# First modulation split between TensorE and VectorE, folds moved behind the first gates, and gate vectors turned in blocks

### What is the reference?

```python
for l in range(DEPTH):                      # DEPTH = 2
    shift, scale, gate = split(silu(cond) @ w_ada[l] + b_ada[l], 3)
    h = rmsnorm(x, norm_pre[l]) * (1 + scale) + shift
    if l % 2 == 0:                          # layer 0
        q_lat, kv_lat, k_pe, gate_a, pool_in, gate_b = split(h @ w_in, SPLITS_AB)
        q   = rmsnorm(q_lat, q_norm) @ w_uq
        ckv = rmsnorm(kv_lat, kv_norm)
        o_a = mla_attend(...)               # latent attention, 4 heads, 4352 keys
        o_b = multiscale_pool(pool_in, w_pool) * pool_scale
        out = concat(o_a * silu(gate_a), o_b * silu(gate_b)) @ w_out
    else:                                   # layer 1: gated MLP over chunks of 128
        out = mixer_c(h)
    x = x + gate * rmsnorm(out, norm_post[l])
```

### What does the change do?

- The scale third of the first modulation stays on TensorE (8 pieces). The shift third comes transposed and is computed by VectorE: one multiply with accumulation for each piece and each of the two conditions, against SiLU(cond) broadcast over the partitions (`sc0`). All 16 pieces have buffers of their own, so their loads are issued without waiting; the small loads and the x of block 0 are issued by ScalarE.
- The transposes of block 0 come ahead of the turning of the row, and their evacuation (`evac1`) behind it.
- In block 0 the first two gate stages come ahead of the folds. ScalarE evacuates the fold of the pooling weights; `pool_scale` is applied later, in the pooling evacuation, by a form with a per-partition scalar and two instructions instead of one. The loads of the first half of `W_g` are issued ahead of those of `W_pool` and `W_piT`.
- SiLU(cond) is stored to DRAM as one run from `sc0`; the post-norm gates are transposed by VectorE in 32x32 blocks and stored in runs of 32 elements.

```diff
@@ -26,7 +26,7 @@
 N_CACHED = (S_T + PAST) // 128
 N_KEYS = N_CACHED + P_SEQ * P_T // 128
 ARENA, ARENA_END = 16512, 229344
-S_SLOTS = (1, 2)
+S_SLOTS = (0, 1)
 
 
 def block(b):
@@ -65,17 +65,22 @@
         for p in range(2):
             stage("trans1", {"t": 1}, slot=True, p=p, **block(b))
 
+    def gates1(B):
+        for p in range(2):
+            stage("gate", {"g": 1}, slot=True, p=p, p_sl=(), **B)
+
     def pooled(b, u_sl, sb_sl):
         for p in range(2):
             stage("pool", {"p": 1}, slot=True, p=p, u_sl=u_sl[2 * b:2 * b + (3 if b + 1 < N_SB else 2)], g_sl=sb_sl[2 * b:2 * b + 2], **block(b))
 
     stage("setup")
     rot[0] = 2
-    stage("ada0", {"ada": 16}, slot=True)
+    stage("ada0", slot=True)
     norm1(0)
-    stage("ada0row", slot=True)
+    trans1(0)
     stage("ada0fin", slot=True)
-    trans1(0)
+    for sl, v in spots("trans1", 2):
+        stage("evac1", sl=sl, sn=v - 1, p=int((sl, v) == spots("trans1", 1)[0]), **block(0))
     u_sl, sb_sl = [], []
     for b in range(N_BLOCKS):
         B = block(b)
@@ -84,6 +89,7 @@
         for p in range(2):
             stage("k", {"rs": 1, "sq": 4, "kd": 1}, slot=True, p=p, t_sl=t_sl, **B)
         if b == 0:
+            gates1(B)
             stage("foldq", slot=True)
             for p in range(4):
                 stage("foldu", slot=True, p=p)
@@ -92,8 +98,8 @@
         u_sl = spots("u", 2 * N_BLOCKS)
         if b + 1 < N_BLOCKS:
             norm1(b + 1)
-        for p in range(2):
-            stage("gate", {"g": 1}, slot=True, p=p, p_sl=(), **B)
+        if b:
+            gates1(B)
         stage("qt", {"qt": 1}, slot=True, **B)
         if b == 0:
             stage("cache", slot=True)
@@ -311,7 +317,9 @@
     cckv = din("cckv", [PAST, 128])
     ckpe = din("ckpe", [PAST, 64])
     condT = din("condT", [128, 8, 2])
-    w_ada0 = din("w_ada0", [D, 2 * D])
+    w_ada0s = din("w_ada0s", [D, D])
+    w_ada0b = din("w_ada0b", [8, 128, D])
+    cond = din("cond", [2, D])
     w_ada1 = din("w_ada1", [32, 128, D])
     b_ada0 = din("b_ada0", [128, 2, 8])
     b_ada1 = din("b_ada1", [128, 4, 8])
...
@@ -416,11 +426,11 @@
         sa = at("sa", [128, 2, 4, 512], F32)
         sb = at("sb", [128, 4, 512], F32)
         where[0] = stage0
-        ada_f = at("ada_f", [128, 8, D], F32)
+        ada_f0 = at("ada_f0", [128, 8, D], F32)
         where[0] = stage0 + 36864
         temps = where[0]
         where[0] = phase1 + 40960
-        ada_r = at("ada_r", [128, 2 * D], F32)
+        ada_r = at("ada_r", [128, D], F32)
         where[0] = temps
         qb = at("qb", [128, 2, 6, 512], BF16)
         mixb = at("mixb", [128, 2, 4, 512], BF16)
@@ -433,8 +443,17 @@
         W_pool = at("W_pool", [128, 4, 128], BF16)
         W_uqT = at("W_uqT", [128, 4, 256], BF16)
         W_ukT = at("W_ukT", [128, 4, 128], BF16)
-        psc_bc = at("psc_bc", [128, 512], F32)
         W_pef = at("W_pef", [128, 2, 4, 128], F32)
+
+        where[0] = end1 - 8192
+        sc0 = at("sc0", [128, 2, D], F32)
+        where[0] = phase1 + 16384
+        ada_f1 = at("ada_f1", [128, 4, D], F32)
+        where[0] = phase1 + 32768 + 8192 + 8192 + 7168
+        ada_f2 = at("ada_f2", [128, 4, D], F32)
+        ada_j0 = at("ada_j0", [128, 2, D], BF16)
+        ada_p = [ada_f2[:, 0], ada_f2[:, 1], ada_f1[:, 0], ada_f1[:, 1]] + [ada_f0[:, 2 * i] for i in range(4)]
+        ada_d = [ada_f2[:, 2], ada_f2[:, 3], ada_f1[:, 2], ada_f1[:, 3]] + [ada_f0[:, 2 * i + 1] for i in range(4)]
 
         where[0] = phase1
         q2 = at("q2", [128, 2, 6, 512], BF16)
...
@@ -550,32 +570,21 @@
                 k = a["k"]
                 if k == "setup":
                     e.dma_start(out=condc[:], in_=condT[:]).then_inc(cond_in, 16)
+                    e.dma_start(out=sc0[:].rearrange("p j c -> p (j c)"), in_=cond.rearrange("j c -> (j c)").unsqueeze(0).partition_broadcast(128)).then_inc(cond_in, 16)
                 elif k == "ada0":
-                    for i in range(16):
-                        if i == 8:
-                            for dst, src in ((badac0, b_ada0), (badac1, b_ada1), (nprec, npre_c), (npostc, npost_c),
-                                         (qnc, qnorm_c), (lngc, ln_gc), (lnbc, ln_bc), (id2, id2_d)):
-                                e.dma_start(out=dst[:], in_=src[:]).then_inc(small_in, 16)
-                            e.dma_start(out=kvn_bc[:], in_=kvn.partition_broadcast(128)).then_inc(small_in, 16)
-                            for t in range(4):
-                                e.dma_start(out=x1[:, t, :], in_=rows(0, t, 1, "x")[:, 0, :]).then_inc(x_in[0], 16)
-                        if i >= 8:
-                            e.wait_ge(ada_done, i - 7)
-                        e.dma_start(out=ada_f[:, i % 8, :],
-                                    in_=w_ada0[(i // 2) * 128:(i // 2 + 1) * 128, (i % 2) * D:(i % 2 + 1) * D]).then_inc(ada_in[i % 8], 16)
+                    for i in range(8):
+                        e.dma_start(out=ada_p[i], in_=w_ada0s[i * 128:(i + 1) * 128, :]).then_inc(adap_in[i], 16)
+                        e.dma_start(out=ada_d[i], in_=w_ada0b[i]).then_inc(adad_in[i], 16)
+                    e.wait_ge(sct_ok, 3)
+                    e.dma_start(out=sc_d.rearrange("j c -> (j c)").unsqueeze(0), in_=sc0[0:1].rearrange("p j c -> p (j c)")).then_inc(sc_out, 16)
                     e.dma_start(out=W_pef[:], in_=w_qpe[:]).then_inc(pef_in, 16)
-                    e.dma_start(out=psc_bc[:], in_=pscale.partition_broadcast(128)).then_inc(pef_in, 16)
                     e.dma_start(out=ropeK[:], in_=rope_k[0:512].rearrange("(t p) c -> p t c", p=128)).then_inc(ropeK_in, 16)
                     e.dma_start(out=ropeT[:], in_=rope_t[:, :, 0:512]).then_inc(ropeT_in, 16)
                     e.wait_ge(foldu_in, 32)
-                    e.wait_ge(wga_in, 128)
                     for t in range(4):
                         e.dma_start(out=x1[:, 4 + t, :], in_=rows(1, t, 1, "x")[:, 0, :]).then_inc(x_in[1], 16)
                 elif k == "prefetch1":
                     b = a["b"]
-                    if b == 3:
-                        for j in range(2):
-                            e.dma_start(out=sc_d[j].rearrange("(c p) -> p c", p=128), in_=scT[:, :, j], allow_slow_non_contiguous=True).then_inc(sc_out, 16)
                     if b + 2 < N_BLOCKS:
                         e.wait_ge(xn_ok, 4 * (b + 1))
                         for t in range(4):
@@ -615,7 +624,7 @@
                         e.wait_ge(free[sl], v)
                     b = N_BLOCKS - 1
                     e.dma_start(out=mix_d[b, :, 4:8, :], in_=mixb[:, b % 2]).then_inc(mixb_out[b % 2], 16)
-                    e.wait_ge(sc_out, 32)
+                    e.wait_ge(sc_out, 16)
                     e.dma_start(out=bs_bc[:], in_=b_s.partition_broadcast(128)).then_inc(scb_in, 16)
                     for j in range(2):
                         e.dma_start(out=sc_bc[:, j, :], in_=sc_d[j:j + 1, :].partition_broadcast(128)).then_inc(scb_in, 16)
@@ -640,10 +649,10 @@
                         e.wait_ge(adad_ok, a["adad"] + 2)
                         e.dma_start(out=ada_s[:, i % 4, :], in_=w_ada1[i]).then_inc(adas_in[i % 4], 16)
                 elif k == "ada1fin":
-                    e.wait_ge(gp_ok, 1)
-                    for l in range(2):
-                        for j in range(2):
-                            e.dma_start(out=gp_d[l, j].rearrange("(c p) -> p c", p=128), in_=gPc[:, l, j, :], allow_slow_non_contiguous=True).then_inc(gp_out, 16)
+                    e.wait_ge(gp_ok, 2)
+                    gp_v = gp_d.rearrange("l j (c q i) -> q (l j c) i", q=4, i=32)
+                    for i in range(4):
+                        e.dma_start(out=gp_v[i], in_=gPt[32 * i:32 * i + 32, :]).then_inc(gp_out, 16)
                     e.wait_ge(gp_out, 64)
                     e.dma_start(out=gateP0[:], in_=gp_d[0, 0:1].partition_broadcast(128)).then_inc(gp_in[0], 16)
                     e.wait_ge(mixb_out[0], 16)
@@ -696,22 +705,21 @@
 
             for a in plan:
                 k = a["k"]
-                if "sl" in a and k != "pv":
+                if "sl" in a and k not in ("pv", "evac1"):
                     S, Sb, done = SL[a["sl"]], SLb[a["sl"]], full[a["sl"]]
                     if a["sn"]:
                         e.wait_ge(free[a["sl"]], a["sn"])
                 if k == "ada0":
                     e.wait_ge(sct_ok, 1)
-                    for i in range(16):
-                        e.wait_ge(ada_in[i % 8], 16 * (i // 8 + 1))
+                    for i in range(8):
+                        e.wait_ge(adap_in[i], 16)
                         for c in range(2):
-                            ins = e.matmul(SL[2 + i % 2][0:2, c * 512:(c + 1) * 512], scT[:, i // 2, :],
-                                           ada_f[:, i % 8, c * 512:(c + 1) * 512], start=i < 2, stop=i >= 14)
-                        ins.then_inc(ada_done if i < 14 else full[2 + i % 2])
```

(92 more changed lines are left out.)

### What does the profiler show before the change?

How to read it: one execution, slowest core, us unless ns; L and a number is a source line. 1 busy time by engine, 2 the same in 40 slices (tenths; PEclk the granted TensorE clock), 3 DMA queues, 4 the chain that set the end, 5 groups by cost and what they waited for, 6 DMA issues and landing times.

```text
span 1914.4 us, 35066 instructions; the slowest of 8 cores (1903.4 to 1914.4 us)
## 1 busy us (share of the span) xinstructions
PE 1821.6 (95%) x12973; PEld 947.3 (49%) x12973; DVE 888.0 (46%) x1393; ACT 1012.5 (53%) x1425; POOL 262.6 (14%) x444
## 2 busy tenths in 40 slices
PE   4799999999999999989999998999999999999997
PEld 0345455555555555545555554444444444444443
DVE  0334544431333333321111115767767777777775
ACT  1144455447777777767777775434434334344342
POOL 1301110100000200000000002213213223133130
PEclk8799999999999999989999999999999999999998
DMA  9923643324131594161110003022021131130111
GB/s 256 201 102 143 135 163 144 128 72 124 45 106 46 146 194 125 45 65 64 51 51 2 12 2 110 18 93 94 18 110 67 45 111 56 56 121 34 67 45 45
DMA packets 59653, 168.02 MB, mean 88 GB/s; under 512 B 14560, under 2 KB 23392, under 8 KB 56032
## 3 DMA queue, kind: packets, MB, share of 16 engines
q1 hardware_dynamic: 50608, 149.85, 24.3%
q0 software_dynamic: 8880, 15.93, 5.3%
HBM read 134.74 MB, written 46.95 MB: 95 GB/s over the span
## 4 chain that ended last, share of the span: by engine, by line
PE 82%; DVE 5%; ACT 3%; issue 3%; POOL 2%; SPq 1%; DMA 1%; another core or an unknown queue 1%; DVEq 0%; ACTq 0%; POOLq 0%
PE ps L693 43%; PE ps L843 13%; PE ps L857 13%; PE ps L840 8%; DVE sb_z L1315 1%; POOL sb_epsd L1325 1%; POOL sb_rstd L1327 1%; ACT sb_hT L968 1%; ACT sb_junk L947 1%; PE ps L823 1%; DMA sb_ada_f<-w_ada 1%; PE ps L927 1%; PE ps L708 1%; DVE sb_h1T L1261 1%; DVE sb_z L1248 1%
## 5 line engine op out<-in xcount | busy, mean ns | idle before, releaser
L1000 ACT ACTIVATE sb_PT<-ps 128x1024 bf16<-128x1024 f32 x552 | 536.5, 1021 | 171.5 <-PE ps L840 159.9
L843 PE MATMUL ps<-sb_q,sb_ckvT 128*128 128x512 bf16 x1088 | 328.5, 384 | 8.8 <-ACT sb_PT L1000 7.2
L857 PEld LDWEIGHTS ps<-sb_ckv_aug,sb_PT 128*128 128x128 bf16 x4416 | 277.3, 98 | 78.2 <-issue 15.6
L857 PE MATMUL ps<-sb_ckv_aug,sb_PT 128*128 128x129 bf16 x4416 | 306.0, 221 | 5.3 <-DVE sb_Oc L1180 2.8
L693 PE MATMUL ps<-sb_h1T,sb_W_inc 128*128 128x512 bf16 x1280 | 282.8, 379 | 0.0
L1325 POOL TENSOR_SCALAR sb_epsd<-sb_ms 128x1 f32<-128x1 f32 (+1 forms) x150 | 65.9, 439 | 1210.1 <-ACT sb_junk L947 1208.3
L1180 DVE COPY sb_Oc<-ps 128x387 f32<-128x387 f32 (+1 forms) x60 | 27.2, 509 | 379.8 <-PE ps L857 379.8
L693 PEld LDWEIGHTS ps<-sb_h1T,sb_W_inc 128*128 128x128 bf16 x1280 | 124.0, 98 | 143.9
L947 ACT ACTIVATE sb_junk<-ps 128x1024 bf16<-128x1024 f32 (+2 forms) x160 | 106.8, 674 | 166.2 <-PE ps L693 166.2
L840 PE MATMUL ps<-sb_q,sb_kpeT 64*128 64x512 bf16 x1088 | 165.9, 382 | 0.0
L693 PE MATMUL ps<-sb_W_inc,sb_h1T 128*128 128x512 bf16 x640 | 141.9, 382 | 11.6 <-DVE sb_z L1315 8.4
(11 more groups left out here) (149 smaller groups left out, 2013.8 us busy)
## 6 DMA issues: line engine op xcount, KB each, us to landing
sb_x<-xs SPq DMA_DIRECT2D x32, 512.0 KB, 9.0
sb_ada_s<-w_ada SPq DMA_DIRECT2D x32, 512.0 KB, 5.5
sb_ada_f<-w_ada SPq DMA_DIRECT2D x16, 512.0 KB, 16.6
sa_d<-sb_sa SPq DMA_DIRECT2D x8, 1024.0 KB, 5.1
sb_sa<-sa_d SPq DMA_DIRECT2D x8, 1024.0 KB, 7.6
sb_x3a<-xs SPq DMA_DIRECT2D x16, 512.0 KB, 6.9
sb_x3b<-xs SPq DMA_DIRECT2D x16, 512.0 KB, 6.9
ys<-sb_x3a SPq DMA_DIRECT2D x16, 512.0 KB, 3.4
```

Source lines behind the costliest of these rows:

```text
L843: ins = e.matmul(out, ckvT[:, j * 128:(j + 1) * 128], q_[:, h0 + h, p0:p0 + w], start=not rope_first, stop=rope_first)
L857: ins = e.matmul(O_acc(n0 + n_), P_[:, c:c + 128], ckv_aug[:, j, 0:129], start=new and (n0 + n_) % 3 == 0, stop=(a["end"] or not a["sample ...
L1000: e.activation(out=PT[:, a["f"] % 4], in_=SL[a["sl"]][:], func=AF.Exp, scale=SM_SCALE).then_inc(free[a["sl"]])
```

### How long did it take before?

| | before |
|---|---|
| median of 3 runs | 1917.66 us (1915.34 to 1923.34) |
| the profiled execution's own time | 1915.46 us |
| span of its slowest core (core 5) | 1914.4 us |
| TensorE busy in the span | 1821.6 us (95%) |
| VectorE busy | 888.0 us (46%) |
| ScalarE busy | 1012.5 us (53%) |
| GpSimd busy | 262.6 us (14%) |
| chain that ended last | TensorE 82%, VectorE 5%, ScalarE 3%, issue 3% |

### What was expected?

Loads were taken to bound 10 to 50 us, then a TensorE chain up to 94.88. Gains of 13 us before the key projection and about 7 from the gates gave 1917.7 - 20 = 1898 us, between 1889 and 1911.

### What happened to the run time?

Change in run time: -0.86%.

The changed kernel takes 1900.81 us (median of 4 runs, 1899.32 to 1902.26) against 1918.35 us before (4 runs, 1915.34 to 1923.34): ratio 0.9914, 95% interval 0.9896 to 0.9933, so 0.7 to 1.0% faster. The span of the slowest core fell from 1914.4 to 1899.5 us in the profiled executions.

What follows compares the result with a forecast made beforehand.

Steps and rivals of the forecast that it cites:

- the gate stores lie far from any wait: Stores of the post-norm gates: nothing was said to wait near them, so the forecast sum gave them no term.
- past that TensorE hardly pauses: After the start: TensorE busy 20.00 of 20 us from 100 us on, so time gained earlier is kept.
- 13 us forecast up to the key projection: Start of block 0: the key projection should begin near 60 us instead of 73.31, 13 us gained.
- the last modulation load stays near 50 us: Loads at the start: bytes stay about the same, 1 MB of broadcast condition added, so the last load's time holds.
- the transposes run before the modulation is done: Start of block 0: the transposes no longer follow the modulation; part of the 13 us gained before the key projection.
- TensorE mostly waits: First 95 us: TensorE mostly idle, behind full DMA engines from 10 to 50 us, then behind a chain of its own.
- The gates in the wait: Between 82.28 and 94.88 us: 32 gate matmuls fill TensorE's wait, about 7 us gained if their weights have landed.
- The gain reaches the end nearly whole: From 100 us to the end: TensorE hardly pauses, so nearly all of the 20 us gained at the start remains.
- VectorE's modulation passes: Start: VectorE gets 16 passes of 1.22 us, 19.5 us in all, mostly under the loads.
- The strongest way to the other side: Rival: loads bound up to 95 us, gate and fold weights late, time 1921 us; within 0.5% was given 0.11.

### Why the prediction's time was right and its reasons were not

The prediction gave 1898 us and the kernel took 1900.81, a gain of 17.5 us where 20 were forecast. It put all of that gain into the start. Nearly all of it came from the one part that it dismissed, so that the time came out right is luck: a gain of about 20 us that mostly failed to come was replaced by one that was not forecast.

**Main cause: the stores of the post-norm gates.** The step that failed was "the gate stores lie far from any wait", which put them at nothing. It is so that nobody needs their result for 300 us (they have landed by 855 us, and VectorE first reads a gate vector at 1155). But the 4,096 single 4-byte elements, sent in the middle of the attention phase, hold up ScalarE and TensorE: before, TensorE was busy 18.69 us of the 25 from 825 to 850 us, at granted clock 0.80, and after 24.90 at 1.00. With the new stores (128 runs of 32 elements) alone in the old kernel the ratio was 0.9914, the same as the whole change; with the old stores put back into the changed kernel it was 1.0002 (0.9989 to 1.0015). With the new stores alone, attention fell from 702.7 to 709.1 us, depending on the core, to 694.2 to 694.3 on every core. A second step failed with the first: "past that TensorE hardly pauses" was read from one stretch, 100 to 120 us, and the same trace held the 18.69 of 25 us.

The Trainium skill (DMA: Bandwidth & Descriptors, section Specifications) says that transfers below 512 B are done as read-modify-write and miss the line rate. The trace agrees that they are slow: 4 KB took 23.6 us to land as single elements, with four such stores under way, and 1.4 us in 128-byte runs. Those runs are below 512 B too, so this rule does not tell the two apart, and no run here shows the read-modify-write itself. What cost time here was not the slow store but the engines standing still beside it.

**Why 17 us and not 10 to 12.** Between the profiled executions the median core gains 10 us in attention with the whole change and 11.5 with the stores alone. The timed runs gain more, and on the median core as well as on the slowest: with the stores alone the median core's span fell from 1915.85 to 1899.45 us, by 16.4, and the slowest core's from 1920.3 to 1903.1. So it is not that the slowest core loses more than the others. The loss differs from one execution to the next: with the old stores put back attention took 711.25 us at the median, 17.0 above the 694.25 without single elements, and in the profiled execution of the kernel before 705.75. That execution was a short one (median core 1909.8 us), which fits a small loss there; no trace of its longer runs shows it.

**The start: 13 us forecast up to the key projection, at most 4 measured.** Two steps failed. First, the trace read was that of the slowest core, whose key projection began at 73.31 us, the last of the eight; their median was 67.65 before and 68.15 after. (Three further profiles with the old start have 69.6 to 71.35, one with the new start 68.55.) Even on that core it came only 4.1 us earlier, because of the second: "the last modulation load stays near 50 us" was about right (TensorE's last chunk began at 53.42 us), but the other end of the start moved. The x of block 0 was issued at 7.7 us instead of 23.0, beside 8.4 MB of modulation weights that were now sent without waiting for buffers, and was first used at 49.1 us instead of 41.9 (the same core; 48.25 instead of 38.7 on the median core). Behind it the root of the norm stood in GpSimd's queue behind the issue of ten weight loads, and the transposes and the turning then followed in order. So "the transposes run before the modulation is done" gained nothing: x, root, normalization, transposes and turning became the path. Two runs show it. With half of the modulation loads left out, x came 5.1 us earlier and hT 5.65, not the 14 to 17 that 4.2 MB would be if their bytes alone set it; with the root ahead of the weight loads, hT came 3.35 us earlier. The premise "TensorE mostly waits" was also too strong: it was busy 51.5 of the 80 us from 10 to 90 us before.

**The gates in the wait: 7 us forecast, about 3 kept.** The gates did fill the wait behind the key projection. From hT to the start of the attention phase the medians went from 372.7 to 369.55 us, and the other profiles agree (371.45 to 373.05 with the old start, 368.55 to 368.95 with the new). Part of the gain was given back at once: TensorE was busy 16.40 of 20 us from 100 to 120 us, where before it did not pause, waiting on the norm of the next block.

**"The gain reaches the end nearly whole".** The start's own gain was 2.1 us when attention began. The phase behind attention took 2.4 us longer at the median (765.65 to 768.05), for a reason that no run isolated; with the old stores put back it took 766.05. In that kernel the median core did end 3.5 us earlier than in the kernel before (1912.3 instead of 1915.85 us), about what the gates in the wait gave, but the slowest core, which sets the time, gained nothing.

**What held.** VectorE's modulation passes took 1.223 us each, as read from the later thirds before. On the slowest core 12 of the 16 ran by 51.3 us, under the loads, and the last four from 59.5 to 64.2, behind the norm. The strongest way to the other side was that the loads remain the bound of the start and nothing is gained. It described the start better than the forecast did: x came late beside the loads, and without the new stores the time was that of the kernel before.

**What stays open:** through what the stores stop the engines. For ScalarE the profile names a remote releaser, for TensorE in places none at all. It takes no deep queue: sent one store at a time, the same elements cost 8.6 to 27 us. Nor does every stall need full DMA engines on the same core: ScalarE stood still for 6.48 us while their share was 0.00 from 830 to 834 us. No run tested whether other cores' stores do it, or whether the engines wait there for their instructions.

### What carries over to other kernels?

Price a store by its number of runs and by what else is running, not by who waits for it: here 16 KB in single elements, stored while ScalarE and TensorE hand work back and forth (two exponentials in 2.4 us), cost about 1% of the kernel, and the same bytes in runs of 128 cost nothing that shows. Look through the steady phase for slices where the busy share and the granted clock dip together, and ask which transfers land there. Read a start on all cores before forecasting from it, and when loads are issued at once, ask which small one at the head of a chain now shares the engines with them.

### What did the runs show of the hardware that was not expected?

- 4,096 single 4-byte elements cost the attention phase 11.5 us at the median core in one execution and 17.0 in another, 2,048 cost 7.2 us. In each, ScalarE's late starts have a remote releaser, 5.0 to 13.2 us in sum for each core before, and none with runs of 128 bytes.
- 2,048 such elements in the projection phase of the kernel before (SiLU(cond), from 199.3 us on) cost TensorE nothing that shows: on core 5 it was busy 5.00 of 5 us in every slice from 195 to 225 us, and on the others at least 4.30, as in slices without such stores (4.30 on core 2 from 150 to 155 us).
- Sent one at a time, the same stores split the chip in pairs of cores in the one execution: attention took 702.8 to 704.2 us on cores 2, 3, 6, 7, and 718.4 to 721.0 on 0, 1, 4, 5.
